# The last stage of a hybrid block: pair order, memory keys and values, wide products

## The edit

Branch b's last products (`wbr6`, `wbr7`) and the group norm of pair 6 move into the mix stage, together with a fifth unit of `wa`; lnx weight and bias of the last pairs are multiplied by the gate ahead of time. The memory's transposed rows are kept in one fp32 array in place of a high and a low one, and keys and values are made from unrounded weights with one plain fp32 matmul where there were three. Units of `mka` to `mkc` and `mv` are no longer rounded. Most products for keys come after `wo` and after `cq`. Of the five gain rows two are loaded at first, behind two units, and three later. `wo`, `co` and `fd` compute their left half fully and then the right, and squares and gain of the left half are made when it is ready. ACT copies the query before it makes further roundings.

```diff
--- before.py
+++ after.py
...
-PE_LAST = ["seq1", "wbr6", "seq2", "wbr7", "seq3", "yv", "seq4", "wa00", "seq5", "wa01", "seq6", "wa02", "seq7", "wa10", "seq8", "wa11", "seq9", "wa12",
-           "seq10", "wa20", "seq11", "wa21", "seq12", "wa22", "seq13", "wa30", "seq14", "wa31", "Y", "wa32"]
+PE_LAST = ["seq1"] + [name for n in range(2, STATE_STEPS + 1) for name in (f"seq{n}", WA_THIRDS[n - 2])] + ["Y"] + WA_THIRDS[STATE_STEPS - 1:]
...
-PE_GATES.update({13: ["wbr0", "wbr1"], 14: ["wbr2", "wbr3"], 15: ["wbr4", "wbr5"], 17: ["yT"]})
-WA_IN_MIX = 4
+PE_GATES.update({13: ["wbr0", "wbr1"], 14: ["wbr2", "wbr3"], 15: ["wbr4", "wbr5"], 16: ["wbr6", "wbr7"], 17: ["yT"]})
+WA_IN_MIX = 5
...
-UNITS = [("wa", 6), ("mka", 2), ("wz", 2), ("mkb", 1), ("wo", 8), ("mkc", 1), ("cq", 4), ("mv", 4), ("co", 4)]
+UNITS = [("wa", 6), ("wz", 2), ("mka", 1), ("wo", 8), ("mkb", 1), ("cq", 4), ("mkc", 2), ("mv", 4), ("co", 4)]
...
-WHOLE = ("co",)
+WHOLE = ("mka", "mkb", "mkc", "mv", "co")
...
-        e.memT = [e.placed(n, [P, KT, MEM], split + k * KT * MEM * 4, F32R) for k, n in enumerate(("memory_hi", "memory_lo"))]
+        e.memT = e.placed("memory_T", [P, KT, MEM], split)
...
+              14: ["wbl", "z sum", "z mean", "z center", "z var", "z ms", "z rs"], 15: ["z out"]}
...
+            elif name == "z out":
+                z_done(vec, "rs")
+                vec.wait_ge(e.bonus_made, 4)
+                for j in range(2):
+                    head = slice(NORMED + j * N, NORMED + (j + 1) * N)
+                    stt(out=e.y_tok[:, head], in0=e.y_tok[:, head], scalar=e.gst[:, 3, of_z.start + j:of_z.start + j + 1], in1=e.gated_weight[:, j * N:(j + 1) * N],
+                        op0=ALU.mult, op1=ALU.mult).then_inc(z_step, 1)
+                z_done(vec, "scale1")
+                tt(z_wide, z_wide, e.gated_bonus[:, 0:P], ALU.add).then_inc(z_step, 1)
...
+            def row(n, arrived):
+                sp.dma_start(rowg[:, n % ROW_PLACES], bass.AP(tensor=d["g_rows"].tensor, offset=n * D, ap=[[0, P], [1, D]])).then_inc(arrived, 16)
+
+            first = MIX_LOADED + 2
+            for u in range(MIX_LOADED, first):
+                load_unit(e, sp, u)
             sp.dma_start(x[:], d["x_win"][OWN:, :]).then_inc(x_in, 16)
-            for n in (ROW_POST_MIX, ROW_PRE_CROSS, ROW_POST_CROSS, ROW_PRE_FFN, ROW_POST_FFN):
-                sp.dma_start(rowg[:, n % ROW_PLACES], bass.AP(tensor=d["g_rows"].tensor, offset=n * D, ap=[[0, P], [1, D]])).then_inc(rows_in, 16)
-            for u in range(MIX_LOADED, N_UNITS):
+            row(ROW_POST_MIX, rows_in)
+            row(ROW_PRE_CROSS, rows_in)
+            for u in range(first, FIRST["cq"] + 4):
+                load_unit(e, sp, u)
+            for n in (ROW_POST_CROSS, ROW_PRE_FFN, ROW_POST_FFN):
+                row(n, more_rows_in)
...
+            def wide_unit(name, n, bank, lhs, kts):
+
+                half, k = divmod(n, kts // 2)
+                unit(FIRST[name] + n, bank + half, lhs, HALF, (2 * k, 2 * k + 1), 0, kts - 1)
...
-            def memory_keys(name, first_kt, units=(0,)):
-
-                for n in units:
-                    u = FIRST[name] + n
-                    k = SPLIT_UNITS.index(u)
-                    pe.wait_ge(e.u_low, k + 1)
-                    for m in range(2):
-                        kt = first_kt + 2 * n + m
-                        for h in range(MH):
-                            to = span(4, 2 * HALF)[:, h * MEM:(h + 1) * MEM]
-                            w_high, w_low = (w[k % SPLIT_RING][:, m * HALF + h * P:m * HALF + (h + 1) * P] for w in (e.u_whi, e.u_wlo))
-                            mm(to, w_high, e.memT[0][:, kt], start=kt == 0 and h % 2 == 0, stop=False, skip_group_check=True)
-                            mm(to, w_high, e.memT[1][:, kt], start=False, stop=False, skip_group_check=True)
-                            last = mm(to, w_low, e.memT[0][:, kt], start=False, stop=kt == KT - 1, skip_group_check=True)
+            def memory_keys(u, kt, done):
+
+                pe.wait_ge(u_in[SLOT_OF[u]], arrivals(u))
+                for h in range(MH):
+                    to = span(4, 2 * HALF)[:, h * MEM:(h + 1) * MEM]
+                    weights = e.units[SLOT_OF[u]][:, kt % 2 * HALF + h * P:kt % 2 * HALF + (h + 1) * P]
+                    last = mm(to, weights, e.memT[:, kt], start=kt == 0 and h % 2 == 0, stop=kt == KT - 1, skip_group_check=True)
+                if done:
                     last.then_inc(u_done, 1)
-            def memory_values(units):
-
-                pe.wait_ge(k_copied, 1)
-                for n in units:
-                    for t in range(2):
-                        last = split_product(e, pe, FIRST["mv"] + n, e.ps[4 + t], lambda kt: tuple(w[:, kt, t * P:(t + 1) * P] for w in e.memT), HALF, (2 * n, 2 * n + 1), 0, KT - 1)
+            def memory_values(n, t, done):
+
+                u = FIRST["mv"] + n
+                pe.wait_ge(u_in[SLOT_OF[u]], arrivals(u))
+                for m in range(2):
+                    kt = 2 * n + m
+                    last = mm(e.ps[4 + t], e.memT[:, kt, t * P:(t + 1) * P], e.units[SLOT_OF[u]][:, m * HALF:(m + 1) * HALF], start=kt == 0, stop=kt == KT - 1)
+                if done:
                     last.then_inc(u_done, 1)
+                elif n == LAST["mv"] - FIRST["mv"] - 1:
+                    last.then_inc(half_values, 1)
+            memory_keys(FIRST["mka"], 0, False)
             for n in range(WA_IN_MIX, LAST["wa"] - FIRST["wa"]):
                 unit(FIRST["wa"] + n, n % 2, place(0), HALF, (n // 2 * 2, n // 2 * 2 + 1), 0, KT - 1)
-            memory_keys("mka", 0, (0,))
             pe.wait_ge(y_gated, 1)
-            for n in range(2):
-                last = tr(e.ps[7][:, n * P:(n + 1) * P], y7[:, n * P:(n + 1) * P], e.ident)
-            last.then_inc(yT_mm, 1)
-            memory_keys("mka", 0, (1,))
+            tr(e.ps[2][:, 0:P], y7, e.ident).then_inc(yT_mm, 1)
             pe.wait_ge(yT_lo, 1)
             for n in range(2):
                 unit(FIRST["wz"] + n, n, place(0), HALF, (KT - 2, KT - 1), 0, KT - 1)
-            memory_keys("mkb", 4)
-            transposed(mixed, merged, 0, mT_mm, 2)
-            gemm("wo", 2, place(0), KT, mT_lo)
-            memory_keys("mkc", 6)
-
-            transposed(tmp, xn_made, 0, hT_mm)
+            transposed_half(mixed, 0, merged, 2, mT_mm)
+            memory_keys(FIRST["mka"], 1, True)
+            pe.wait_ge(mT_lo, 1)
+            wide_unit("wo", 0, 2, place(0), KT)
+            transposed_half(mixed, 1, merged, 4, mT_mm)
+            wide_unit("wo", 1, 2, place(0), KT)
+            pe.wait_ge(mT_lo, 2)
+            for n in range(2, 8):
+                wide_unit("wo", n, 2, place(0), KT)
+            for kt in (2, 3):
+                memory_keys(FIRST["mkb"], kt, kt == 3)
+
+            for h in range(2):
+                transposed_half(tmp, h, xn_made, h + 1, hT_mm)
             for n in range(4):
                 if n % 2 == 0:
                     pe.wait_ge(hT_lo, n // 2 + 1)
                 unit(FIRST["cq"] + n, 0, place(1), HALF, (2 * n, 2 * n + 1), 0, KT - 1)
-            memory_values((0,))
-            pe.wait_ge(q_copied, 1)
-            for h in range(MH):
-                last = tr(e.ps[1][:, h * P:(h + 1) * P], q[:, h * P:(h + 1) * P], e.ident)
-            last.then_inc(qT_mm, 1)
-            memory_values((1,))
+            for kt in range(4, KT):
+                memory_keys(FIRST["mkc"] + (kt - 4) // 2, kt, kt % 2 == 1)
+                if kt == 5:
+                    pe.wait_ge(q_copied, 1)
+                    for h in range(MH):
+                        last = tr(e.ps[1][:, h * P:(h + 1) * P], q[:, h * P:(h + 1) * P], e.ident)
+                    last.then_inc(qT_mm, 1)
+            pe.wait_ge(k_copied, 1)
+            for t in range(2):
+                memory_values(0, t, t == 1)
             pe.wait_ge(qT_copied, 1)
             pe.wait_ge(hT_lo, 2)
             for h in range(MH):
                 last = mm(span(6, 2 * HALF)[:, h * MEM:(h + 1) * MEM], qT[:, h], km[:, h], start=True, stop=True, skip_group_check=True)
             last.then_inc(s_mm, 1)
-            memory_values((2, 3))
+            for n in (1, 2):
+                for t in range(2):
+                    memory_values(n, t, t == 1)
+            memory_values(3, 0, False)
             pe.wait_ge(s_norm, 2)
...
+            memory_values(3, 1, True)
             pe.wait_ge(pT_copied, 1)
-            pe.wait_ge(v_copied, 1)
-            for h in range(MH):
-                for t in range(2):
-                    last = mm(e.ps[4][:, h * P:(h + 1) * P], vm[:, t, h * P:(h + 1) * P], pT[:, 2 * h + t], start=t == 0, stop=t == 1, skip_group_check=True)
+            for t in range(2):
+                pe.wait_ge(v_copied, t + 1)
+                for h in range(MH):
```

(153 more changed lines are left out.)

219 lines of the change are left out of this document (114 added, 105 removed).

## The program it belongs to

```python
def memory_cross_attention(h, mem_n, w_q, w_kv, w_o):
    q = (h @ w_q).reshape(B, S, MEM_HEADS, MEM_HEAD_DIM)          # 4 heads of 128
    k, v = jnp.split(mem_n @ w_kv, 2, axis=-1)                    # 256 memory rows
    s = jnp.einsum('bshd,bmhd->bhsm', q, k) * (MEM_HEAD_DIM ** -0.5)
    pr = jax.nn.softmax(s, axis=-1)
    return jnp.einsum('bhsm,bmhd->bshd', pr, v).reshape(B, S, MEM_WIDTH) @ w_o

# per layer; all widths are 1,024 but FFN_HIDDEN = 2,816 and MEM_WIDTH = 512
h = rms_norm(x, g_pre_mix); proj = h @ w_in
y_a = rwkv7_time_mix(...)      # recurrence per head of 64, group norm per head, bonus, gate
y_b = chunk_attention(...)     # 16 heads
mixed = sigmoid(z_ga) * (y_a @ w_branch_a) + sigmoid(z_gb) * (y_b @ w_branch_b)
x = x + rms_norm(mixed @ w_out, g_post_mix)
h = rms_norm(x, g_pre_cross); m = rms_norm(mem, g_mem)
x = x + rms_norm(memory_cross_attention(h, m, ...), g_post_cross)
h = rms_norm(x, g_pre_ffn)
x = x + rms_norm((silu(gate) * up) @ w_ffn_out, g_post_ffn)    # gate, up = split(h @ w_ffn_in)
```

## Where the time went without the edit

| | |
|---|---|
| median of 3 runs | 879.95 us (875.82 to 881.24) |
| profiled execution: time, span of its slowest core | 879.68 us, 877.9 us |
| PE busy; PE weight load | 819.2 us (93%); 650.9 us (74%) |
| DVE busy; ACT busy; POOL busy | 596.4 us (68%); 452.3 us (52%); 119.0 us (14%) |
| spans of the eight cores | 868.1 to 877.9 us |
| mean granted PE clock of the cores | 0.979 to 0.987 |
| DMA | 117.04 MB in 38,232 packets, mean 133 GB/s |

### Its profile

How to read it: one execution, slowest core, us unless ns; L and a number is a source line. 1 busy time by engine, 2 the same in 40 slices (tenths; PEclk the granted TensorE clock), 3 DMA queues, 4 the chain that set the end, 5 groups by cost and what they waited for, 6 DMA issues and landing times. The chain is left out here.

```text
span 877.9 us, 20110 instructions; the slowest of 8 cores (868.1 to 877.9 us)
## 1 busy us (share of the span) xinstructions
PE 819.2 (93%) x8518; PEld 650.9 (74%) x8518; DVE 596.4 (68%) x1166; ACT 452.3 (52%) x676; POOL 119.0 (14%) x55
## 2 busy tenths in 40 slices
PE   3998999999999999999999999999998877889997
PEld 2778779769769868867976976874555765579975
DVE  3626587577678568667757866844565875479986
ACT  5634563456256256346445625626342456368875
POOL 1213212110311311211211131110041000000000
PEclk9998999999999999999999999999999988989999
DMA  8334212112212211321211211139962899269991
GB/s 261 83 93 141 89 52 89 54 56 86 80 57 82 77 62 28 100 87 37 84 59 57 85 51 55 39 120 317 306 211 79 241 342 339 57 200 325 321 361 69
DMA packets 38232, 117.04 MB, mean 133 GB/s; under 512 B 4064, under 2 KB 5232, under 8 KB 38144
## 3 DMA queue, kind: packets, MB, share of 16 engines
q1 hardware_dynamic: 33088, 106.31, 37.6%
q10 hardware_dynamic: 5056, 9.45, 3.6%
HBM read 115.17 MB, written 5.82 MB: 138 GB/s over the span
## 5 line engine op out<-in xcount | busy, mean ns | idle before, releaser
L875 PE MATMUL banks<-act_hi,w_hi 128*128 128x512 f32 (+1 forms) x513 | 198.2, 386 | 0.8 <-PEq L412 0.4
L877 PE MATMUL banks<-act_hi,w_lo 128*128 128x512 f32 (+1 forms) x513 | 180.9, 353 | 0.0
L876 PE MATMUL banks<-act_lo,w_hi 128*128 128x512 f32 (+1 forms) x513 | 180.1, 351 | 0.0
L812 POOL TENSOR_TENSOR w_lo<-w_raw,w_hi 128x1024 fp32r<-128x1024 f32 x31 | 74.6, 2406 | 421.1 <-ACT w_hi L1139 421.1
L875 PEld LDWEIGHTS banks<-act_hi,w_hi 128*128 128x128 f32 x513 | 96.6, 188 | 29.6 <-issue 16.7
L877 PEld LDWEIGHTS banks<-act_hi,w_lo 128*128 128x128 f32 x513 | 96.6, 188 | 11.1
L876 PEld LDWEIGHTS banks<-act_lo,w_hi 128*128 128x128 f32 x513 | 97.0, 189 | 9.1 <-issue 1.9
L1512 DVE TENSOR_TENSOR lane_products<-a_lanes,inverse_lanes 128x126 f32<-128x126 f32 (+22 forms) x248 | 77.5, 312 | 5.4
L1391 DVE SCALAR_TENSOR_TENSOR state<-banks,chunk_decay,chunk_add 128x64 f32<-128x64 f32 x112 | 31.7, 283 | 70.6 <-PE banks L903 70.6
L1514 DVE TENSOR_TENSOR inverse_lanes<-inverse_lanes,lane_products 128x126 f32<-128x126 f32 (+22 forms) x248 | 63.6, 257 | 8.5
L268 PE MATMUL banks<-unit_hi,y_hi 128*128 128x352 f32 (+1 forms) x152 | 53.9, 355 | 10.0 <-DVE y_lo L1964 5.3
(11 more groups left out here) (324 smaller groups left out, 1683.1 us busy)
## 6 DMA issues: line engine op xcount, KB each, us to landing
w_raw<-in_wblocks SPq DMA_DIRECT2D x51, 512.0 KB, 3.8
ring<-in_units SPq DMA_DIRECT2D x28, 512.0 KB, 11.7
ring<-in_ffn_units SPq DMA_DIRECT2D x25, 352.0 KB, 8.2
ring<-in_mix_units SPq DMA_DIRECT2D x14, 512.0 KB, 11.5
tail_more_units<-in_ffn_units SPq DMA_DIRECT2D x15, 352.0 KB, 8.3
bias_scratch<-ext_scratch SPq DMA_DIRECT2D x8, 640.0 KB
bias<-bias_scratch ACTq DMA_DIRECT2D x8, 640.0 KB, 4.0
tail_more_units<-in_units SPq DMA_DIRECT2D x10, 512.0 KB, 15.7
```

The costliest lines, as they stand in the source:

```text
L812: tt(wlo[:, n % SPLITS], loaded(pool, *SPLIT_BLOCKS[n]), whi[:, n % SPLITS].bitcast(F32), ALU.subtract).then_inc(w_lo, 1)
L875: mm(to, whi[:, s, kt], e.hi[:, kt, cols], start=kt == 0, stop=False)
L876: mm(to, whi[:, s, kt], e.lo[:, kt, cols], start=False, stop=False)
L877: last = mm(to, wlo[:, s, kt], e.hi[:, kt, cols], start=False, stop=kt == KT - 1)
```

## On the chip

Run time went up by 0.57%.

The changed kernel takes 885.26 us (median of 13 runs, 881.07 to 887.52) against 881.06 us before (median of 13 runs). The ratio is 1.0057 with a 95% interval of 1.0038 to 1.0076: slower by about 5 us, where 10 us less had been forecast.

The account below looks back on a forecast made before the run. PE was taken as busy nearly all the last stage, leaving idle gaps and chains between products to win. Terms: -4.3 - 5.0 + 4.5 - 4.2 = -9 us; predicted 871 us, range 863 to 879.

Parts of the forecast that it names:

- The wait and the keys ahead of the output product: Last stage: 5.33 us gap shrinks to about 1 us, gaining 4.3 us; key matmuls leaving this place gain another 5.0 us.
- Behind the output product: Keys cost 10.7 us instead of 2.9, values 14.3 instead of nearly 16.0; with waits filled, put at 4.5 us loss.
- The plain matmuls themselves: Memory keys and values in plain fp32: 0.45 us per 256-column key matmul, 0.89 us per value matmul.
- What fills waits, and the clock: Behind the output product, some 3.5 us of added keys fill norm-chain waits; the clock of 0.84 leaves a little to win.
- The halves: Three chains each lose one square (0.70 us) and a gain product estimated at as much: 3 x 1.4 = 4.2 us gain.
- Pair 6 and branch b: Their work only moves to another place in the kernel, effect about 0.
- The rival that all 11 us of added plain matmuls would show: Plain fp32 fills no waits, DVE's roundings still pace the output product, little gained ahead: about 884 us; no separate chance given.

## Review

### Why the prediction was wrong

The kernel became about 5 us slower (881.06 to 885.26 us), where 871 us had been predicted. The main cause is a block on ACT and DVE that the prediction did not have: on a core that keeps its clock, ACT waited 17.36 us to round the first feed-forward unit, with the residual's squares and the query copy behind it, and PE waited 12.16 us for the query. With these roundings alone moved behind the softmax, and nothing else altered, the kernel took 871.42 us: 14 us came back. A second cause, worth 5 to 7 us, is the new order of the last state stretch. With both undone the kernel took 864.80 us in another set of runs, 16 us below the old time, so the rest of the change gave more than the 9 us that the sum had, and for reasons that the sum in part did not name.

- **The wait and the keys ahead of the output product** (predicted: 4.3 us from the earlier loads, 5.0 us from keys that leave this place, and 1.4 us from halves). Right in the wait and the keys, and by luck in the sum. From the first matmul of the last stage to the query product core 0 took 40.2 us before (682.86 to 723.02) and 29.6 us after (681.01 to 710.59): 10.6 us less, where the three terms give 10.7. All of it came ahead of the output product (21.5 to 10.9 us). Keys gave 4.5 us of it, and the transposes with their chain and its waits, 3.78 us of them ahead of the output product, gave 4.1. Another 2.5 us came from the first branch's weight units at the head of the stage: one of two had moved into the mix stage, and before, PE ran part of them at half the clock (starts 0.43 us apart in place of 0.23). The branch's last two units took 0.5 us more. Over the whole stretch the mean granted clock was 0.88 to 0.92 on the eight cores before and 1.00 on seven of them after. The sum had neither the moved unit nor the clock.
- **Behind the output product** ("I put this part at 4.5 us of loss"). This is the step that failed: on core 0 the loss was 15.7 us (32.0 to 47.7 us from the query product to the cross output product). It counted PE's matmuls and left out the order of the two engines that feed PE. With keys and values no longer rounded, the ring of four rounded units holds the feed-forward part's first units as soon as the four query units are used, while their loads still stand behind thirteen others: three gain rows, two units of keys, four of values and four of the cross output. Before, the four units rounded ahead of the query copy were those of the values, whose loads had landed, they stood behind the residual's squares, and the query was transposed at 738.65 us on core 0, 15.6 us behind the query product's start; after, 21.7 us behind it, and the values that had filled the time before the query were now all still to be done.
- **The plain matmuls themselves** (predicted: 0.45 us for a key, 0.89 us for a value, and values at about their old cost). The single sizes are right. Eight matmuls of keys take 3.45 us from start to start, 0.43 us for one; eight of values take 6.86 us, 0.86 us for one. The Trainium skill, FP8 and Floating Point Precision, TensorE Precision Notes, puts true fp32 at four passes through the array; the trace agrees roughly, with two records for each such matmul and 0.43 us for 256 columns where a rounded one of the same width starts every 0.12 us. The old cost of the values was read too high: the stretch of 16.0 us held 48 rounded matmuls of the values, which at full clock start every 0.23 us and so cost about 11 us, not 16. With that the prediction's own terms add up to some 7.6 us of loss (7.8 for keys, 3.3 for values, less 3.5 that fill waits) in place of 4.5.
- **What fills waits, and the clock** (predicted: 3.5 us of keys fill waits, and the clock leaves "a little to win back"). Both sized too small, and this made up for the last point. With the roundings moved, query product to cross output product took 33.8 us on all eight cores, where before three took 31.9 to 32.0 us and five 33.7 to 33.9: 0 to 1.9 us of loss, not 4.5. On core 0 PE's idle time in this stretch fell from 7.8 to 1.9 us, and the granted clock rose from 0.89 to 1.00 (from 0.85 on five cores). I estimate the clock at 3.5 to 5 us, from the missing 0.11 to 0.15 of 32 to 34 us.
- **The halves** (predicted: 1.4 us off each of three chains). Sized too large. On core 0, from the start of the output product's last matmul to the query product it was 0.4 us (6.36 to 5.97 us), from the cross output product to the feed-forward part 0.6 us (12.35 to 11.73 us), and from the start of the last matmul to the end 0.3 us (6.4 to 6.1 us): 1.3 us of 4.2. From the first feed-forward matmul to the end core 0 took 105.5 us before and 106.0 us after, with waits of PE of 1.26 and 0.81 us for roundings at its start where before there was one of 1.32.
- **Pair 6 and branch b** ("only move, about 0"). The second miss, and it is what puts the kernel above the old time and not merely level with it. The time is that of the slowest core. With the new order of the last state stretch 43 of 200 core spans had a mean clock below 0.98 and averaged 882.8 us against 873.5 and 874.2 for the rest; in the two profiles of the changed kernel the three such cores ran this stretch at half the clock, its steps 1.56 us apart in place of 0.92. With the old order there, block and all else unchanged, the kernel took 881.09 us beside 886.43 us, and none of 40 core spans had such a clock (of 32 in an earlier set two had, and there it fell only from about 700 us on); with the old order and the roundings moved it took 864.80 us where the roundings moved alone gave 871.42. That the low clock in this stretch comes with this order is shown by these runs. Why it does is not: dense products left the first steps, and roundings moved too, and the two were not tried apart. On the cores that keep their clock the term was not 0 either, but a small gain: core 0 began its last stage 1.9 us earlier with more work ahead of it, and PE's wait at the head of the stage fell from 2.27 to 0.33 us.

On core 0 of the changed kernel the account runs so: 10.6 us won up to the query product, 15.7 lost from there to the cross output, 0.6 won, 0.5 lost, which makes the stage 5.0 us longer (190.0 to 195.0 us). It began 1.9 us earlier (682.86 to 681.01), so the core ended 3.1 us later. It was one of the three quickest before; over the eight cores the median stage grew from 192.5 to 195.2 us.

The rival that all 11 us of added plain matmuls would show, at about 884 us, named nearly the measured time and not its reason: the same matmuls were in the kernel that took 871.42 us.

The Trainium skill, PSUM — Partial Sum Buffer, Engine vs sequencer instructions, calls the queues of ScalarE and VectorE strict FIFO. The trace agrees: squares whose input was ready at 716.46 us started at 729.54, behind a rounding that waited for its load.

### What to carry to other kernels

When units are taken out of a ring of prepared operands, the ring runs that much further ahead of the main line, and an engine that works in program order then waits for loads it does not need yet. After such a change list, for each preparation, when its load can land, and place it behind everything that is ready sooner and that somebody waits for. And where the time is that of the slowest of eight cores, a stretch in which PE depends on another engine at every step deserves a look at all cores' clocks: the median core may say that nothing happened. A stretch that comes out at the forecast sum is also worth a look at its terms: here a clock that nobody had forecast stood in for halves that gave a third of their share.

### What the runs showed of the hardware that was not expected

The granted clock of PE fell to half in a stretch where the profile shows PE nearly always busy, and it stayed there until about 691 us. On core 3 of the changed kernel the windows read 0.88, 0.50 and 0.50 from 660 to 690 us with PE busy 8.96, 10.00 and 9.67 of 10 us; core 0 of the same execution reads 1.00 three times with 8.96, 10.00 and 8.10 us. Ahead of the fall the two cores ran the same instructions with nearly the same idle times (0.78 and 0.77 us for the state, then 0.27 us). The two levels, 0.50 and 1.00, are the 1.2 and 2.4 GHz that the Trainium skill names (TensorE: Matmul & The Clock Gate, What's actually happening); the trace agrees, with rounded matmuls of 512 columns 0.23 us apart at the upper level and 0.43 us at the lower. What decides which core falls is left open.

The clock also fell behind a wait, and filling the wait kept it up. In the kernel before, PE stood 4.86 us on core 0 for the rounding of the first values unit, and the matmuls behind it started 0.43 us apart, with a granted clock of 0.66 from 730 to 740 us. In the changed kernel, where PE stood 12.16 us for the query, it read 0.76 and 0.73 from 720 to 740 us. In the kernel with the roundings moved plain matmuls for keys stand there, no wait between the query product and the cross output product is longer than 1.11 us, and the clock reads 1.00 throughout. So matmuls that cost more on paper were nearly free.
